# Attention scores: the products open the PSUM banks, and the mask is added last over the blocks it acts on

### What is the reference?

```python
SEQ = 256                       # two query tiles of 128
# diff, moba, mla: causal
s = jnp.einsum('bhqd,bhkd->bhqk', q, k).astype(f32)
s = jnp.where(k_pos[None, :] <= q_pos[:, None], s, -jnp.inf)
p = jax.nn.softmax(s, axis=-1)
# swa: a window of 128 keys, so the block (query tile 1, key tile 0) is masked too
band = (dist >= 0) & (dist < SWA_WINDOW)
s = jnp.where(band & prev_ok, s, -jnp.inf)
```

### Which lines change?

The two mask matmuls of a pair move behind the twelve products. The first product into each bank now carries the start flag. The causal mask is multiplied over the blocks 0 and 2 alone (the two diagonal ones, 256 columns, a read and a write of two pieces each); the window mask still covers all three blocks, 384 columns. The number of matmuls stays the same, and the last mask matmul is now the one that tells VectorE that the scores are complete.

```diff
             def score_products(mixer, hp):
 
                 p = score_pair(mixer, hp)
-                mask = band if mixer == "swa" else causal
-                for c in range(2):
-                    pe.matmul(pair[p][:, c, 0:3 * P], ident_b[:, :], mask[:, :], start=True, stop=False)
                 for rows, cols, keys in ((slice(P, 2 * P), slice(P, 3 * P), SEQ), (slice(0, P), slice(0, P), P)):
                     for i, j in ((0, 0), (0, 1), (1, 0)):
                         for c in range(2):
                             parts = heads(mixer, hp, c)
-                            m = pe.matmul(pair[p][:, c, cols], parts[i][0][:, rows], parts[j][1][:, 0:keys], start=False,
-                                          stop=(i, j, keys) == (1, 0, P))
+                            pe.matmul(pair[p][:, c, cols], parts[i][0][:, rows], parts[j][1][:, 0:keys],
+                                      start=(i, j, keys) == (0, 0, SEQ), stop=False)
+                masked = slice(0, 3) if mixer == "swa" else slice(0, 3, 2)
+                mask = (band if mixer == "swa" else causal)[:, :].rearrange("p (b n) -> p b n", b=3)[:, masked, :]
+                for c in range(2):
+                    blocks = pair[p][:, c, 0:3 * P].rearrange("p (b n) -> p b n", b=3)[:, masked, :]
+                    m = pe.matmul(blocks, ident_b[:, :], mask, start=False, stop=True)
                 return m
```

### What does the profiler show before the change?

One profiled execution on the slowest core, in us unless ns is written; L12 is line 12 of the kernel. 1 busy time (PEld: TensorE's weight loads), 2 busy tenths in 40 slices (PEclk: granted clock), 3 DMA queues, 4 the chain that ended last, 5 costly groups with the idle time before them and its releaser, 6 DMA issues.

```text
span 1532.0 us, 19087 instructions
## 1 busy us (share of the span) xinstructions
PE 1461.6 (95%) x7727; PEld 1228.4 (80%) x7727; DVE 982.9 (64%) x1416; ACT 820.8 (54%) x1325; POOL 43.6 (3%) x72
## 2 busy tenths in 40 slices
PE   7988999999999999999999999889999989899988
PEld 6777888888878888878888888778888867888886
DVE  6673666565646655683765567637655689868984
ACT  6684444354534443473544355835433458846883
POOL 3000000000000000000000000000000020102010
PEclk9999999999999999999999999999999989989998
DMA  8433454554324554533445464324455544425430
GB/s 290 165 111 111 166 212 171 198 187 148 127 110 165 187 197 173 180 115 110 166 173 212 165 210 153 145 90 181 169 202 182 174 132 144 166 75 172 148 111 28
DMA packets 119476, 242.13 MB, mean 158 GB/s; under 512 B 3050, under 2 KB 48924, under 8 KB 119388
## 3 DMA queue, kind: packets, MB, share of 16 engines
q1 hardware_dynamic: 117616, 237.25, 43.7%
q0 software_dynamic: 1408, 3.52, 1.0%
q10 hardware_dynamic: 364, 0.13, 0.0%
HBM read 239.84 MB, written 1.05 MB: 157 GB/s over the span
## 4 chain that ended last, share of the span: by engine, by line
PE 82%; ACT 7%; DVE 6%; DMA 3%; issue 1%; ACTq 0%; SPq 0%; DVEq 0%
PE pair L1159 17%; PE pair L1161 16%; PE pair L1160 16%; PE pair L1524 16%; PE pair L1525 8%; PE pair L1350 3%; DVE wlo L1677 2%; PE pair L1253 2%; PE pair L1313 2%; ACT whi L693 2%; PE pair L1329 1%; DMA raw<-in_w_in 1%; ACT xparts L725 1%; DVE xparts L1714 1%; PE pair L1308 1%
## 5 line engine op out<-in xcount | busy, mean ns | idle before, releaser
L1677 DVE TENSOR_TENSOR wlo<-raw,whi 128x2048 fp32r<-128x2048 f32 (+2 forms) x240 | 506.4, 2145 | 85.0 <-ACT whi L693 84.2
L693 ACT ACTIVATE whi<-raw 128x2048 fp32r<-128x2048 f32 (+2 forms) x240 | 417.4, 1783 | 94.3 <-DMA raw<-in_mlp_w_down 29.0
L1524 PE MATMUL pair<-xparts,whi 128*128 128x512 f32 x1024 | 364.2, 400 | 7.1 <-DVE xparts L1714 7.1
L1525 PE MATMUL pair<-xparts,wlo 128*128 128x256 f32 x1024 | 287.5, 281 | 0.0
L1159 PE MATMUL pair<-whi,ahi 128*128 128x512 f32 x640 | 255.5, 399 | 5.6 <-DVE alo L1714 5.6
L1159 PE MATMUL pair<-whi,xparts 128*128 128x512 f32 (+2 forms) x624 | 244.9, 392 | 10.2 <-issue 4.2
L1161 PE MATMUL pair<-whi,alo 128*128 128x512 f32 x640 | 251.7, 393 | 0.0
L1160 PE MATMUL pair<-wlo,ahi 128*128 128x512 f32 x640 | 251.3, 393 | 0.0
L1524 PEld LDWEIGHTS pair<-xparts,whi 128*128 128x128 f32 x1024 | 192.4, 188 | 57.3 <-issue 6.9
L1161 PE MATMUL pair<-whi,xparts 128*128 128x512 f32 (+2 forms) x624 | 237.8, 381 | 0.0
L1160 PE MATMUL pair<-wlo,xparts 128*128 128x512 f32 (+2 forms) x624 | 237.8, 381 | 0.0
(11 more groups left out here) (248 smaller groups left out, 1440.1 us busy)
## 6 DMA issues: line engine op xcount, KB each, us to landing
raw<-in_mlp_w_up SPq DMA_DIRECT2D x32, 2048.0 KB, 8.6
raw<-in_mlp_w_down SPq DMA_DIRECT2D x32, 2048.0 KB, 7.6
raw<-in_diff_w_in SPq DMA_DIRECT2D x22, 1024.0 KB, 7.3
raw<-in_w_in SPq DMA_DIRECT2D x10, 2048.0 KB, 7.8
raw<-in_moba_w_in SPq DMA_DIRECT2D x12, 1024.0 KB, 6.1
raw<-in_diff_w_out SPq DMA_DIRECT2D x4, 2048.0 KB, 7.7
raw<-in_w_uq SPq DMA_DIRECT2D x4, 1152.0 KB, 5.5
raw<-in_moba_w_out SPq DMA_DIRECT2D x2, 2048.0 KB, 8.5
```

What stands on the lines that cost most here:

```text
L693: act.activation(whi[:, s, cols], raw[:, s, cols], ACT.Copy).then_inc(*t["hi_split"].one())
L1524: pe.matmul(sums, w_hi[:, k, cols], xparts[:, :, k, :], start=k == 0, stop=False)
L1525: m = pe.matmul(sums[:, 0:SEQ], w_lo[:, k, cols], xhi[:, k, :], start=False, stop=k == KT - 1)
L1677: dve.tensor_tensor(wlo[:, s, cols], raw[:, s, cols], whi[:, s, cols].bitcast(FP32), ALU.subtract)\
```

### How fast was the old version?

| what | value |
|---|---|
| time, median of 3 runs | 1535.72 us (1531.08 to 1537.73) |
| profiled execution: its own time | 1533.86 us |
| profiled execution: its span | 1532.0 us |
| TensorE busy (PE) | 1461.6 us, 95% of the span |
| VectorE / ScalarE busy | 982.9 us, 64% / 820.8 us, 54% |
| chain that ended last | PE 82%, ACT 7%, DVE 6%, DMA 3%, issue 1% |
| all 80 mask matmuls (L1308) | median 326 ns for one |

### What was predicted before the run?

The prediction took TensorE, busy 95% of the span, to bound the kernel. Mask columns saved 0.106 us in each of 32 causal groups, 3.4 us in all, with order at 1 us either way: 1532.3 us, range 1527.5 to 1537 us.

### Did it help?

The kernel needs nearly the same time, 0.45% less.

| | before | after |
|---|---|---|
| time, median of 14 runs | 1533.14 us (1531.08 to 1537.93) | 1525.92 us (1524.45 to 1530.40) |
| ratio, 95% interval | | 0.9955 (0.9946 to 0.9965) |
| profiled execution: its own time | 1533.86 us | 1527.01 us |
| span | 1532.0 us | 1525.2 us |
| TensorE busy | 1461.6 us | 1454.8 us |

In the two profiled executions TensorE's busy time fell by 6.8 us, as much as the span. The other engines did the same work: VectorE 981.8 us against 982.9, ScalarE 821.4 against 820.8.

The account below looks back on a forecast made before the run.

Parts of the forecast that it names:

- columns count in full: Score groups on TensorE, busy 95% of the span: 256 of 3072 columns fewer saves 0.106 us in each of 32 causal groups.
- at the pace of columns alone: Window pair groups of two masks and twelve products: 3072 columns at 0.41 ns each take the whole 1.26 to 1.27 us.
- its weight loads are hidden: Mask matmuls in score groups: nothing of the 326 ns recorded for one beyond its columns is to be had.
- the new order costs or gives little: Masks behind the products in each group: an estimated 1 us either way, with as many bf16 and fp32r switches as before.
- VectorE waits no longer for the masks than it did for the products: End of a score group: VectorE, waiting in 24 cases, now waits for a mask, but the group ends 0.1 us earlier.
- a strided mask behind short products could cost 0.15 us each: Two-piece mask matmuls with unhidden weight loads: 64 times, 9.6 us against 3.4 us gained, ending at 1542 us.
- The sign of the forecast: Whole kernel: faster, by 3.4 us or 0.2% of the time.
- a change within 0.5%: Whole kernel time: chance 0.87, against 0.08 for faster and 0.05 for slower by over 0.5%.

### Why was the prediction wrong: right that TensorE's columns count in full, wrong that nothing else in the group did?

The prediction was 1532.3 us from 1535.72, a gain of 3.4 us, with a range of 1527.5 to 1537 us; measured were 1525.92 us, 7.2 us under the 1533.14 us of the kernel before in the same comparison. Not all of the distance to 1532.3 is the effect: 2.6 us of it is that the three first runs of the kernel before had a higher median than all fourteen.

**The main cause of the measured gain is a pair of equal terms in each causal score group with 64 rows: 256 mask columns fewer (0.10 us), and a bf16 mask in place of an fp32 matmul, mostly a projection, as the first one after TensorE changes from 64 to 128 rows (0.11 us).** In a causal group between two projections the stretch from the last projection before it to the second behind it fell from 1.83 to 1.62 us. With the masks moved behind the products and all 384 columns kept it was 1.72 us (the kernel: 1530.4 us against 1533.1), so the order is worth 0.11 us and the columns 0.10 us. With the changed kernel's order and columns, but identity and mask in fp32r, it was 1.72 us again (the kernel: 1531.4 us): the gain of the order is the shorter bf16 weight load, 99 ns against 189. The columns give 3.2 us in 32 causal groups; the order gives 2.6 us if all 24 causal groups of 64 rows get 0.11 us, and the window pairs at most 0.9 us more. The sum, 5.8 to 6.7 us, lies in the interval of 5.4 to 8.3 us; about 0.5 to 1.4 us of the median is not accounted for. Nor do the whole times follow the groups more closely than that: with fp32r masks the kernel took about 1.6 us more than its groups explain, and with one mask first and one last (1528.0 us) it gained 5.1 us where its groups explain 2.9.

Point by point:

- **That TensorE is the bound and columns count in full: right.** 0.106 us a causal group was forecast; between the kernel with the order alone and the changed one 0.10 us was measured.
- **That a group runs "at the pace of columns alone" and its weight loads are hidden: wrong, and the step that failed.** The prediction counted 768 mask columns and 2304 product columns, found 1.26 us for 3072 columns, and took the match as proof. The match was a coincidence. The products of the two heads have 64 rows each and run side by side, so they take the time of 1152 columns, 0.5 us, and 0.84 us passed. With the masks, columns make 0.8 us of the 1.26, and 0.4 to 0.45 us is lost, nearly all at the changes between 128 and 64 rows: about 0.1 us behind the masks, 0.1 us at the first pair of products and 0.15 us at the last, with 0.05 us at a pair between them. A further 0.1 us is lost at the first projection behind the group, whose second matmul starts 0.33 us after the first where 0.23 is steady. The prediction ended its stretch at the start of that projection, and it is this loss, a weight load that was not hidden, that the new order takes away.
- **That the new order costs or gives little (1 us either way), since the changes between bf16 and fp32 work are as many as before: wrong.** The order alone brought 2.7 us. The number of these changes is indeed the same, and so is that of the changes of rows; what differs is which weights are loaded first behind a change of rows. That the changes of rows themselves cost is shown by one more of them: putting the masks between the products, which adds one change of rows out and one back and puts the projection first behind the products again, made the kernel 11.3 us slower than the changed one (1537.2 us) with the same matmuls. Of the 0.34 us in a group, 0.11 are the order and 0.23 the change out and back. In groups of 96 rows, where products don't run side by side, the order alone changed nothing in the stretch shown: 1.91 us either way.
- **That VectorE waits no longer for the masks than it did for the products: right.** It waited 47.6 us in 23 cases against 48.4 us in 24.
- **That a strided mask behind short products could cost 0.15 us each: did not happen.** With the mask read and written in two pieces of 128 columns the group took 0.10 us less than with one piece of 384, which is what the columns are worth, and the mask's weight load is shorter than that of the fp32 matmul that stood there (99 ns against about 190).

The sign of the forecast was right, and so was a change within 0.5%, though barely (the ratio is 0.9955, 0.9946 to 0.9965). The size and the range were not: an order effect of 1 us either way was allowed, and it was near 3 us one way.

### What carries over to other kernels?

Compare a stretch with its columns one kind of matmul at a time: where two matmuls start together or a pair takes the time of one, a total that matches hides what is lost beside it. Where a kernel changes between half-height and full-height matmuls, keep the products of half height together, count each change (0.23 us for one more out and back here), and put behind them whatever matmul has the cheapest weights, before the fp32 work: a bf16 mask there was worth 0.11 us a group.

### What did the runs show of the hardware that was not expected?

- Two fp32r products with 64 rows, for heads in different halves of the partitions, took 0.12 us for 256 columns each, one after the other with 96 rows 0.24 us.
- After 64-row products the first full-height matmul costs part of its weight load in the open: the distance from its start to the second projection's was 0.33 us where 0.23 us is steady. With a bf16 mask there the loss shrinks by about 0.1 us, and one mask does nearly as much as two (0.09 and 0.11 us, medians of eleven groups).
- 128x128 weights were loaded in 99 ns (median) in bf16 and in 189 ns in fp32r.
